# Running eight blocks of the second projection inside the last expert tile, and six ring places in the first

**Trace summary.** The page is one execution under the profiler, slowest core; times in us unless marked ns, Lnnn a source line. Parts: engine busy times, 40 slices in busy tenths (PEclk is TensorE's granted clock), DMA queues, the critical chain, the costliest instruction groups (busy, mean ns, idle before and its releaser), DMA issues.

```text
span 4310.0 us, 47615 instructions
## 1 busy us (share of the span) xinstructions
PE 2889.9 (67%) x16592; PEld 1297.9 (30%) x16592; DVE 2803.9 (65%) x5874; ACT 1465.4 (34%) x4706; POOL 1282.5 (30%) x1306
## 2 busy tenths in 40 slices
PE   6887788766666566665656978886555565555665
PEld 4555565332221122221112566542111111111111
DVE  1167887697646755665675789669764674674554
ACT  2113675322223322222233468533222222222222
POOL 1002222123333333333333222112333333343332
PEclk9898899887887777777877989998777768777767
DMA  8447897669999999999998778666999999999997
GB/s 292 176 154 293 346 361 262 229 248 396 402 414 405 402 411 402 411 408 417 416 408 340 266 252 292 223 228 243 406 419 421 417 415 417 414 416 418 415 421 326
DMA packets 230192, 1508.71 MB, mean 350 GB/s; under 512 B 25408, under 2 KB 29504, under 8 KB 64960
## 3 DMA queue, kind: packets, MB, share of 16 engines
q0 software_dynamic: 185504, 1353.53, 78.4%
q1 hardware_dynamic: 44448, 152.14, 9.6%
HBM read 1501.38 MB, written 4.19 MB: 349 GB/s over the span
## 4 chain that ended last, share of the span: by engine, by line
DMA 41%; PE 26%; DVE 20%; issue 6%; ACT 5%; POOL 2%; SPq 0%; ACTq 0%; DVEq 0%; POOLq 0%
DMA work<-expert_dram,work 39%; PE psum L893 10%; DVE work L1792 5%; PE psum L925 4%; DVE work L1836 3%; PE psum L738 3%; PE psum L831 3%; DVE work L1844 2%; POOL work L2054 2%; ACT work L1266 1%; PE psum L808 1%; DMA ring<-w_mod_dram 1%; PE psum L742 1%; PE psum L792 1%; DVE stat L1580 1%
## 5 line engine op out<-in xcount | busy, mean ns | idle before, releaser
L893 PE MATMUL psum<-work 64*64 64x512 f32 x8192 | 1428.2, 827 | 1103.1 <-ACT work L1266 1103.1
L1792 DVE SCALAR_TENSOR_TENSOR work<-work,psum 128x1024 f32<-128x1024 f32 x1024 | 1247.6, 1220 | 991.2 <-DMA work<-expert_dram,work 987.2
L2054 POOL DMA_INDIRECT work<-expert_dram,work x1024 | 978.4, 955 | 1739.6 <-PE psum L893 1608.1
L893 PEld LDWEIGHTS psum<-work 64*64 64x64 f32 x8192 | 328.8, 168 | 2144.3 <-ACT work L1266 1877.9
L1257 ACT ACTIVATE work<-work 128x2 f32<-128x2 f32 x512 | 104.1, 203 | 1913.4 <-DVE work L1792 1913.3
L2036 POOL DMA_INDIRECT work<-expert_dram,work x256 | 274.7, 1073 | 1180.2 <-DVE work L1836 874.4
L1844 DVE SCALAR_TENSOR_TENSOR work<-work 128x1024 f32<-128x1024 f32 x256 | 313.2, 1224 | 106.0 <-DMA work<-expert_dram,work 105.5
L1266 ACT ACTIVATE work<-const,work 128x128 f32<-128x128 f32 x1024 | 347.4, 386 | 0.0
L1836 DVE SCALAR_TENSOR_TENSOR work<-work 128x1024 f32<-128x1024 f32 x254 | 326.9, 1287 | 15.2 <-ACT work L1297 14.7
L845 PE MATMUL psum<-work,ring 128*128 128x512 f32 x512 | 231.5, 607 | 30.5 <-ACT work L1110 30.5
L1260 ACT ACTIVATE work<-work 128x1 f32<-128x1 f32 x1024 | 245.7, 287 | 16.8
(11 more groups left out here) (199 smaller groups left out, 2887.6 us busy)
## 6 DMA issues: line engine op xcount, KB each, us to landing
ring<-w_mod_dram SPq DMA_DIRECT2D x96, 512.0 KB, 6.1
ring<-w_in_dram SPq DMA_DIRECT2D x80, 512.0 KB, 4.6
ring<-w_query_dram SPq DMA_DIRECT2D x64, 512.0 KB, 6.0
work<-expert_dram,work POOLq DMA_INDIRECT x1280, 8.8
ring<-w_out_dram SPq DMA_DIRECT2D x32, 512.0 KB, 6.5
work<-rpb_dram POOLq DMA_DIRECT2D x2, 2688.0 KB, 17.0
xT<-xT_dram SPq DMA_DIRECT2D x1, 2560.0 KB, 11.8
work<-tables_dram POOLq DMA_DIRECT2D x2, 1024.0 KB, 9.5
```

The source lines that it names most:

```text
L893: last = pe.matmul(out[to:to + HP, cols_], diag[tok, n % NDIAG, tok], rows[(SLOTS * t + s) % NBUF][tok, D + 512 * half:D + 512 * half + 51 ...
L1792: dve.scalar_tensor_tensor(u, u, 1.0, pair[0], ALU.mult, ALU.mult, accum_out=act_in[:, s:s + 1]).then_inc(dot_done, 1)
L2054: pool.indirect_dma_start(rows[m % NBUF], None, a[f"expert{l}"], bass.IndirectOffsetOnAxis(expert[:, t % 2, s:s + 1], 0)).then_inc(row_in[ ...
```

**Old kernel.**

- time, median of 3: 4315.52 us (4315.12 to 4328.44)
- profiled execution: 4312.1 us, span 4310.0 us
- mean granted TensorE clock: 0.818 of full speed
- PE / DVE / ACT / POOL busy: 67% / 65% / 34% / 30%
- DMA: 1508.71 MB, mean 350 GB/s
- chain that ended last: DMA 41%, PE 26%, DVE 20%

**Task.**

```python
def trunk_layer(x, mod, l, ctx, w_in, ...):
    h = rms_norm(x, norm_g[l, 0]) * (1 + scale1) + shift1
    (aq, ak, av), (bq, bk, bv), (cq, ck, cv) = mixer_qkv(h, w_in[l], ...)   # h @ w_in[l], 1024 -> 2560
    ...                                                                     # attention in three head groups
    x = x + gate1 * (o @ w_out[l])
    h2 = rms_norm(x, norm_g[l, 1]) * (1 + scale2) + shift2
    return x + gate2 * peer_ffn(h2, peer_wq[l], peer_keys[l], peer_u[l], peer_v[l])

def peer_ffn(h, wq, keys, u, v):      # each token picks 8 x 16 = 128 experts
    ...
    a = gelu(einsum('tkd,td->tk', u[eb], xb))
    return einsum('tk,tkd->td', a * gb, v[eb])
```

**Change tried.** The tokens of tiles 0 to 2 (384 columns) go through the first eight q and k blocks of the second layer's projection inside slots 70 to 125 of the first layer's last tile, into the PSUM banks 2 and 3, and ScalarE copies each result to `qk`. Those eight weight blocks are loaded once for this and again for the projection, which then computes only the last tile's 128 columns for them. The norm of tiles 0 to 2 starts earlier in the tile and its steps stand closer. Up to the first projection's block 13 the ring has six places, and five until its end; the two new ones lie in memory that is unused until then. The place of a block is the one whose last use ends first in program order, instead of n mod 4.

```diff
 AHEAD = (LT - 1) * P
-AHEAD_SUM, AHEAD_VAR, AHEAD_MULT = 20, 56, 64
+AHEAD_SUM, AHEAD_VAR, AHEAD_MULT = 18, 38, 46
+AHEAD_WIN, AHEAD_AT = 8, 70
+AHEAD_PACE = {AHEAD_AT + i: n for i, n in enumerate(shares(AHEAD_WIN * KC, SLOTS - 2 - AHEAD_AT))}
...
             for step in front_blocks(l + 1):
                 plan += step
+            plan += [("ewin", l + 1, i) for i in range(AHEAD_WIN)]
...
+MORE = 2
+SUM_PLACE = RING + 1
+SUM_BLOCK = 13
...
+def ring_places():
+    place, count, uses, last = [], [], [0] * (RING + MORE), [-1] * (RING + MORE)
+    for n, (what, l, i) in enumerate(ORDER):
+        allowed = RING
+        if n < BLOCK["win", 0, SUM_BLOCK]:
+            allowed = RING + 2
+        elif n <= BLOCK["win", 0, NWIN - 1]:
+            allowed = RING + 1
+        p = min(range(allowed), key=lambda x: last[x])
+        place.append(p)
+        count.append(uses[p])
+        uses[p] += 1
+        last[p] = n + INNER[i] + 0.5 if what == "win" and l == 0 else n
+    return place, count
...
+        ring_more = [at(H_AT + KC * NLAT, KC, P), at(X_AT + D, KC, P)]
...
+        def new_columns(l, i):
+            return slice(AHEAD, NLAT) if l and i < AHEAD_WIN else slice(0, NLAT)
...
-                if n >= RING:
-                    sp.wait_ge(freed[n % RING], n // RING)
-                sp.dma_start(ring[:, n % RING], weights[what][l, i]).then_inc(landed[n % RING], 16)
+                if COUNT[n]:
+                    sp.wait_ge(freed[PLACE[n]], COUNT[n])
+                sp.dma_start(ring_at(n), weights[what][l, i]).then_inc(landed[PLACE[n]], 16)
...
             def norm(ni):
 
+                if ni == 2:
+                    pe.wait_ge(ahead_evac, AHEAD_WIN)
...
-                            last = pe.matmul(out, w[:, k, :], h[:, k, :], start=(k == 0), stop=(k == KC - 1))
+                            tok = new_columns(l, i)
+                            last = pe.matmul(out[:, tok], w[:, k, :], h[:, k, tok], start=(k == 0), stop=(k == KC - 1))
...
+            def ahead_blocks(l):
+                for i in range(AHEAD_WIN):
+                    if i >= 2:
+                        pe.wait_ge(ahead_evac, i - 1)
+                    w = take("ewin", l, i)
+                    for k in range(KC):
+                        if i == 0:
+                            pe.wait_ge(h_done, norm_count(2 * l) + k + 1)
+                        last = pe.matmul(psum[:, 2 + i % 2, 0:AHEAD], w[:, k, :], h[:, k, 0:AHEAD], start=(k == 0),
+                                         stop=(k == KC - 1))
+                        if k == KC - 1:
+                            release(last, "ewin", l, i)
+                        yield
...
+                        if t == LT - 1 and l + 1 < L:
+                            go(ahead, AHEAD_PACE.get(s, 0))
                         go(front, places.get((t, s), 0))
...
+            def ahead_copy(l, i):
+                act.wait_ge(*done("ewin", l, i))
+                act.activation(qk[:, i, 0:AHEAD], psum[:, 2 + i % 2, 0:AHEAD], ACT.Copy,
+                               scale=q_scale(i)).then_inc(ahead_evac, 1)
```

More of the change, by code:

```diff
@@ L323, with inner_blocks @@
 ORDER = list(BLOCK)
+MORE = 2
+SUM_PLACE = RING + 1
+SUM_BLOCK = 13
+def inner_blocks():
+    out, step = [], 0
+    for parts in FRONT_SEQ:
+        n = 0
+        for p, seq in enumerate(parts):
+            for x in seq:
+                blocks = 1 if x != "f" else FRONT_BLOCKS[step] if step < FRONT else 0
+                step += x == "f"
+                n += blocks if p < len(parts) - 1 else 0
+        out.append(n)
+    return out
+INNER = inner_blocks()
+def ring_places():
[12 more added lines that the diff above has]
+    return place, count
+PLACE, COUNT = ring_places()
 def ctx_uses():
@@ L507, in build @@
         h_done = sem("h_done")
+        ahead_evac = sem("ahead_evac")
         proj_evac = sem("proj_evac")
@@ L566, in build @@
         ctx_chosen = sem("ctx_chosen")
-        landed = [sem(f"landed{i}") for i in range(RING)]
-        freed = [sem(f"freed{i}") for i in range(RING)]
+        landed = [sem(f"landed{i}") for i in range(RING + MORE)]
+        freed = [sem(f"freed{i}") for i in range(RING + MORE)]
         row_in = [sem(f"row_in{i}") for i in range(NBUF)]
@@ L586, in cblocks, with ring_at @@
             return cbank(*key).rearrange("p (c t) -> p c t", t=P)
+        ring_more = [at(H_AT + KC * NLAT, KC, P), at(X_AT + D, KC, P)]
+        def ring_at(n):
+            return ring[:, PLACE[n]] if PLACE[n] < RING else ring_more[PLACE[n] - RING]
         def exps(l, kind):
@@ L591, in done @@
         def done(*key):
-            return freed[BLOCK[key] % RING], BLOCK[key] // RING + 1
+            return freed[PLACE[BLOCK[key]]], COUNT[BLOCK[key]] + 1
         PROJ = NWIN + HC
@@ L607, in build, with q_scale @@
         N_INPUTS = 4
+        def new_columns(l, i):
+            return slice(AHEAD, NLAT) if l and i < AHEAD_WIN else slice(0, NLAT)
+        def q_scale(i):
+            return B_SCALE if BQ <= i < BK else 0.125 if AQ <= i < AK else 1.0
         def go(front, n):
@@ L635, in keys_and_values @@
                 sp.dma_start(C["keys"], a["keysT"][l]).then_inc(ctx_keys_in, 16)
-            weights = {"mod": a["w_mod"], "win": a["w_in"], "wout": a["w_out"], "wq": a["w_query"],
+            weights = {"mod": a["w_mod"], "win": a["w_in"], "ewin": a["w_in"], "wout": a["w_out"], "wq": a["w_query"],
                        "cwin": a["w_in"], "cwout": a["w_out"], "cwq": a["w_query"]}
@@ L658, in take @@
                 n = BLOCK[key]
-                pe.wait_ge(landed[n % RING], 16 * (n // RING + 1))
-                return ring[:, n % RING]
+                pe.wait_ge(landed[PLACE[n]], 16 * (COUNT[n] + 1))
+                return ring_at(n)
             def release(last, *key):
-                last.then_inc(freed[BLOCK[key] % RING], 1)
+                last.then_inc(freed[PLACE[BLOCK[key]]], 1)
             def mod_tile(l, j):
@@ L875, in experts @@
                 places = front_places(l, 0)
+                ahead = ahead_blocks(l + 1)
                 pe.wait_ge(scores_in, HC * (l + 1))
@@ L896, in experts @@
                         last.then_inc(row_used, 1)
-                        if t == LT - 1 and s >= AHEAD_SUM + 2 and s % 4 == 2 and s < AHEAD_SUM + 2 + 4 * KC:
+                        if t == LT - 1 and s % 2 == 0 and AHEAD_SUM + 2 <= s < AHEAD_SUM + 2 + 2 * KC:
                             if s == AHEAD_SUM + 2:
                                 pe.wait_ge(y_added, LT * l + LT - 1)
-                            square_sum(2 * l + 2, (s - AHEAD_SUM - 2) // 4)
+                            square_sum(2 * l + 2, (s - AHEAD_SUM - 2) // 2)
+                        if t == LT - 1 and l + 1 < L:
+                            go(ahead, AHEAD_PACE.get(s, 0))
                         go(front, places.get((t, s), 0))
@@ L1145, in project @@
                     if i < NQK:
-                        scale = B_SCALE if BQ <= i < BK else 0.125 if AQ <= i < AK else 1.0
-                        act.activation(qk[:, i, :], psum[:, i % 2, :], ACT.Copy, scale=scale).then_inc(proj_evac, 1)
+                        tok = new_columns(l, i)
+                        act.activation(qk[:, i, tok], psum[:, i % 2, tok], ACT.Copy,
+                                       scale=q_scale(i)).then_inc(proj_evac, 1)
                     else:
@@ L1269, in experts @@
                             ahead(2 * l + 2, s)
+                            if s == SLOTS - 2 and l + 1 < L:
+                                ahead_copy(l + 1, AHEAD_WIN - 1)
                         go(front, places.get((t, s), 0) + places.get((t, s + 1), 0))
@@ L1273, in ahead @@
             def ahead(ni, s):
-                c = (s - AHEAD_SUM) // 4
-                if s % 4 == 0 and 0 <= c < KC:
+                c = (s - AHEAD_SUM) // 2
+                if 0 <= c < KC:
                     if c == 0:
@@ L1284, in ahead @@
                     affine(ni, c)
+                i = (s - AHEAD_AT - 4) // 7 - 1
+                if ni < 2 * L and 0 <= i < AHEAD_WIN and (s - AHEAD_AT - 4) % 7 < 2:
+                    ahead_copy(ni // 2, i)
+            def ahead_copy(l, i):
+                act.wait_ge(*done("ewin", l, i))
+                act.activation(qk[:, i, 0:AHEAD], psum[:, 2 + i % 2, 0:AHEAD], ACT.Copy,
+                               scale=q_scale(i)).then_inc(ahead_evac, 1)
             def ctx_slots(l):
@@ L1831, in add @@
                     dve.wait_ge(ctx_coef, SLOTS * l + s + 1)
+                    if l == 0 and s == 0:
+                        dve.wait_ge(freed[SUM_PLACE], PLACE.count(SUM_PLACE))
                     if s == 0:
```

**Predicted.** It took TensorE, then VectorE work and transfers, to bound the second projection, transfers the last tile, and waits for ring weights to cost time in the first projection. Terms -23 + 10 - 22 = -35 us gave 4281 us, range 4260 to 4300.

**After the run.** Run time went down by 0.92%.

| | before | after |
|---|---|---|
| time, median | 4315.12 us (4308.23 to 4328.44) | 4275.63 us (4263.74 to 4286.28) |
| ratio | | 0.9908, 95% interval 0.9879 to 0.9937 |
| span of the profiled execution | 4310.0 us | 4261.8 us |
| mean granted clock | 0.818 | 0.822 |

A forecast was written before the change was run, and what follows sets the result against it.

The forecast's parts named there:

- First projection, forecast -22 us: In the first layer's projection, two more ring places should remove about 22 us of TensorE's 25.4 us of waits for weights.
- Second projection, forecast -23 us: In the second layer's projection, eight shortened blocks would give back 40 us if TensorE stayed the limit; 23 us was counted.
- the tie of the evictions to the context slots: In the second projection, context slots tie evictions to 31.59 us of VectorE work and 41 us of transfers; hence 23, not 40.
- Last tile, forecast +10 us: In the last tile's slots, set by transfers, reading eight weight blocks twice costs 10 us; 41 us of matmuls fit TensorE's gaps.
- The way to the other side: Added matmuls delay expert-row releases, gathers lose their lead: 1 us on each of 56 slots, 4337 us; slower had chance 0.05.

**Why the time came out as forecast, and its terms did not.**

The main cause of the measured 39.5 us is the first projection's weight ring. With the ring's part alone the kernel took 4272.78 us, against 4312.36 for the kernel before measured beside it; with the eight early blocks alone 4310.96, a ratio of 0.9999. The forecast of 4281 us was the sum of three terms, and two of them had another size.

- **First projection, forecast -22 us, measured -39.** The mechanism was right: loads queued behind the place that a projection block holds. With four places but the new rule for choosing one, the first attention already starts 24.7 us sooner; with six places 39.2 us. The size was taken from TensorE's waits for weights, about 25 us, of which 22 should go, and for waiting that was right: from the projection's first matmul to the attention TensorE's idle time fell by 21.7 us. The term that the forecast left out is the clock. The same 1788 matmul instructions of that stretch took 281.84 us of TensorE instead of 294.98 (-13.1), as the granted clock rose from 0.91 to 0.95 when the gaps closed; three other traces with six places give 282.1 to 284.0 us. Another 4.4 us lie ahead of the projection, where the modulation blocks load sooner (its first matmul at 41.4 instead of 45.8 us). The Trainium skill, "TensorE: Matmul & The Clock Gate", Part 1, says that the default state is throttled and that activity releases it; the 13.1 us agree. In these two traces about 5 us were lost again before the first tile (545.4 to 550.2 us); why was not tried.

- **Second projection, forecast -23 us, measured -7.** The forecast took 40 us of TensorE work away and let VectorE's work and the transfers, some 40 us for the first eight blocks, set the rest. TensorE's saving is real: its busy time in the stage falls from 152 to 116 us. The bound was the failed step: the forecast named the tie of the evictions to the context slots, but priced it by adding up work, and left out the order in which the engines do it. ScalarE finishes the context slots of a block before it evicts the next, each slot needs a gathered row, and the gathers stand in GpSimd's program behind the bias load of 22 us and 10 us of mask additions; VectorE waited 21.4 us for one row, and TensorE 21.0 us behind it. Before, with eight blocks of 6.87 us, TensorE was busy for 152 of the stage's 153 us, so the same load cost it nothing. With the bias moved behind the gathers of block 12 the stage fell only from 145.7 to 136.0 us, so that queue is one part of the stall; with no context slots in the first eight blocks, which frees the evictions of the queue and of the slots together, it fell to 123.3 us. So the tie to the slots accounts for these 22 us, and the queue for 10 of them. How the rest divides among the gathers' buffers, the slot chain and the norms stays open.

- **And what a shorter projection gives, the attention can take back.** With the slots of those eight blocks moved there, the attention took 27.9 us more, since VectorE is busy 227 of 252 us there, and the two stages together took 403.3 us instead of 397.8; the kernel gained nothing over the change (ratio 0.9939 against 0.9908, with intervals that overlap). VectorE's work in the two stages is the same either way, 325.8 and 325.4 us; moving it only moved the time. With the bias moved instead, the attention took back 3 of the 10 us, and the kernel's 4266.28 us are not told apart from the change's 4275.63.

- **Last tile, forecast +10 us, measured about +7.** The two traces without early blocks have 343.8 and 341.7 us, the five with them 347.2 to 353.5, on average 349.4. A tile that does the same work in all seven spreads from 344.4 to 352.6 us, so this isn't clearly told apart from the forecast. I read a DMA share of 1.00 as a full pipe. But in the kernel before, stretches of 40 us at a share of 1.00 to 1.01 ran at 402 to 421 GB/s, and with the early blocks the rate over the tile rose from 400 to 408 GB/s while the share went from 0.98 to 0.99. The Trainium skill, "Perfetto Trace Analysis", Identifying the Most-Contended Engine, calls occupancy misleading for the 16 DMA engines and asks for the memory rate instead; the rows agree. What the early blocks gained in the projection, 7 us, this price takes by the traces, which fits their ratio of 0.9999.

- **The way to the other side, 56 us from late releases of expert rows, did not come.** TensorE's added work went into its gaps: busy 200 and 202 us in the last tile without the blocks, 236 to 245 us with them, at a granted clock of 0.75 and 0.76 against 0.83 to 0.86, and the tile grew by some 7 us.

So the total was right by luck, by two errors of opposite sign: 17 us too little from the ring, 16 us too much from the blocks.

**What to carry to other kernels.**

When a ring is served in a fixed order by one queue, a block that is held long stops every load behind it; place the next load where the program will be done first, before adding places, and count in the clock that comes back when the gaps close. When matmul time is taken out of a stage, follow each eviction back through its engine's program order, and through the queues that feed it, before crediting the time; then look whether the stage behind it shares an engine that is already full. Run the two halves of a double change alone: here one half was the whole gain.

**What the runs showed of the hardware.**

The granted clock moves with TensorE's load in both directions, inside one kernel. In the last tile more matmuls raised it: 0.71 from 2210 to 2250 us before, 0.91 from 2170 to 2210 us after, the same place in the tile, so that a stretch of mixed 1.2 and 2.4 GHz shifted towards the upper level; with the early blocks alone it was 0.91 there too. In the second projection fewer matmuls lowered it: 0.97 in the first 65 us before, 0.76 after, with TensorE busy 36 of 65 us. The first four short blocks there took 9.02 us, 2.25 us each at a granted clock of 0.81, where the same size had run at 1.89 us at 0.95:

```profile
2305.36 9.02 PE L798 MATMUL psum<-work,ring 128*128 128x128 f32 x64 [2.76 <-ACT work L1188]
```

That is a small price here, as TensorE then waited for the slots. And gathered rows of 8 KB ran at up to 421 GB/s, with a DMA share of 1.00 at 402 GB/s as well: the share says nothing about the last few per cent. Three stretches of the last tile before:

```profile
2090.00:2130.00 40.00, 25.73 (x136) 6.11 (x136) 25.52 (x71) 11.79 (x44) 13.70 (x16) 0.83 1.01 421
...
2170.00:2210.00 40.00, 22.67 (x128) 5.17 (x128) 31.07 (x81) 13.24 (x45) 15.04 (x17) 0.74 1.00 402
2210.00:2250.00 40.00, 23.59 (x128) 5.55 (x128) 29.63 (x63) 11.18 (x42) 15.26 (x15) 0.71 1.01 413
```
